# Small experts two steps earlier, one more expert ranked, and two raw slots given up from the first fill, in a one-core routed MoE kernel

## The diff under test

The small steps are 3, 5, ... 25 instead of 5, 7, ... 27 (twelve of them in both). `HEAD` is 3 instead of 4, so 26 experts are ranked instead of 25, step 3's expert comes from the order, and with `FREE_STEP = HEAD` and `GIVEN = {HEAD: 2, ...}` the first two raw slots go over to high parts at pair 16 instead of pair 22, before they have held a load. The rows of step 3 are gathered by the tables by step, which are there only after `pos_made`. That gather stood in iteration 0 of the GpSimd loop and now stands in iteration 1, behind the first scatter and ahead of the gather of step 4. The table `want` of ranks by step is filled to match.

```diff
--- before.py
+++ after.py
@@ -54,9 +54,9 @@
     RAW, SPLIT, XG = 18, 3, 3
     FLIGHT = 4
     H = P // 2
-    FIRST_SMALL, LAST_SMALL, EVERY = 5, 27, 2
+    FIRST_SMALL, LAST_SMALL, EVERY = 3, 25, 2
     SMALLS = (LAST_SMALL - FIRST_SMALL) // EVERY + 1
-    HEAD = 4
+    HEAD = 3
     RANKED = E - HEAD - 3
     LATE, IN_BANKS = 3, 2
     FREE_STEP = HEAD
@@ -661,11 +661,13 @@
             runs = want[:, HEAD:HEAD + EVERY * SMALLS].rearrange("p (i u) -> p i u", u=EVERY)
             nc.gpsimd.iota(want[:, 0:HEAD], [[1, HEAD]], base=RANKED, channel_multiplier=0,
                            allow_small_or_imprecise_dtypes=True)
-            nc.gpsimd.iota(runs[:, :, 0:EVERY - 1], [[EVERY - 1, SMALLS], [1, EVERY - 1]], base=SMALLS,
+            nc.gpsimd.iota(runs[:, :, 1:EVERY], [[EVERY - 1, SMALLS], [1, EVERY - 1]], base=SMALLS,
                            channel_multiplier=0, allow_small_or_imprecise_dtypes=True)
-            nc.gpsimd.iota(runs[:, :, EVERY - 1:EVERY], [[1, SMALLS], [0, 1]], base=0, channel_multiplier=0,
+            nc.gpsimd.iota(runs[:, :, 0:1], [[1, SMALLS], [0, 1]], base=0, channel_multiplier=0,
                            allow_small_or_imprecise_dtypes=True)
-            nc.gpsimd.memset(want[:, E - LATE - 1:E - LATE], float(RANKED - 1))
+            left = E - LATE - HEAD - EVERY * SMALLS
+            nc.gpsimd.iota(want[:, E - LATE - left:E - LATE], [[1, left]], base=RANKED - left, channel_multiplier=0,
+                           allow_small_or_imprecise_dtypes=True)
             nc.gpsimd.iota(want[:, E - LATE:E], [[1, LATE]], base=RANKED + HEAD, channel_multiplier=0,
                            allow_small_or_imprecise_dtypes=True)
             nc.gpsimd.tensor_scalar(apart[:, 0:1], e_col[:], float(E), float(STATIC), ALU.is_ge, ALU.mult)
@@ -721,7 +723,7 @@
             def first_scatter():
 
                 pool.wait_ge(gates_made, 1)
-                put(column(expert(0)), 2)
+                put(column(expert(0)), 1)
                 pool.wait_ge(res_stored, 16 * TILES)
                 pool.wait_ge(y_copied, 1)
                 scatter_rows(dst_now[:], TOKENS - 1)
@@ -747,12 +749,11 @@
                 if s == 1:
                     first_scatter()
                     pool.wait_ge(pos_made, 1)
-                if s < E - XG:
+                    pool.wait_ge(x_turned, 1)
+                    gather_rows(0, src_all[:, column(XG)], TOKENS - 1, H if is_small(XG) else P)
+                if 0 < s < E - XG:
                     pool.wait_ge(x_turned, s + 1)
-                    if s == 0:
-                        gather(XG, 0, 1, src_all[:, column(expert(XG))])
-                    else:
-                        gather_rows(s % XG, src_all[:, column(s + XG)], TOKENS - 1, H if is_small(s + XG) else P)
+                    gather_rows(s % XG, src_all[:, column(s + XG)], TOKENS - 1, H if is_small(s + XG) else P)
                 if 1 < s <= E - LATE:
                     scatter(s - 1)
 
@@ -802,8 +803,8 @@
                 with pool.Fori(0, n) as v:
 
                     pool.wait_ge(x_turned, v + E)
-                    gather(v + E, 0, v * 2 + 3, src_all[:, column(v + E)])
-                    further_scatter(v + E, v * 2 + 4)
+                    gather(v + E, 0, v * 2 + 2, src_all[:, column(v + E)])
+                    further_scatter(v + E, v * 2 + 3)
 
 
         @block.scalar
@@ -1345,7 +1346,7 @@
             def tables_by_step():
 
                 dve.wait_ge(placed, 1)
-                dve.wait_ge(idx_now, 2)
+                dve.wait_ge(idx_now, 1)
                 dve.wait_ge(gate_put, 1)
                 small_cols = slice(FIRST_SMALL, LAST_SMALL + 1, EVERY)
                 V.tensor_copy(src_all[:, 0:E], BOTH_POS[:, 0:E])
```

## The program it belongs to

```python
for i in range(DEPTH):                      # DEPTH = 1
    h = rms_norm(x, norm_mix[i])
    x = x + pool_mixer(h, pool_w[0], pool_scale[0])
    x = x + hier_moe(rms_norm(x, norm_ffn[i]), ...)
return rms_norm(x, norm_final)

# hier_moe ends in grouped_expert_ffn: for every expert e, with the tokens that chose it
g_part, up = jnp.split(xblk @ w_gu[e], 2, axis=-1)      # w_gu[e]: 1024 x 1024
y = (jax.nn.silu(g_part) * up) @ w_dn[e]                # w_dn[e]: 512 x 1024
out = out.at[token].add(y * gate)                       # 1024 tokens x 2 choices
```

## Where the time went without the edit

| what | value |
|---|---|
| time, median of 3 runs | 662.57 us (661.85 to 663.51) |
| the profiled execution | 663.27 us, span 661.5 us |
| PE busy | 622.6 us, 94% |
| DVE busy | 606.2 us, 92% |
| ACT busy | 535.7 us, 81% |
| POOL busy | 157.9 us, 24% |
| chain that ended last | DMA 54%, PE 34%, DVE 5%, ACT 3% |
| DMA of the whole span | 242.83 MB, mean 367 GB/s |

### One profiled run, no edit

One profiled execution on the slowest core, in us unless ns is written; L12 is line 12 of the kernel. 1 busy time (PEld: TensorE's weight loads), 2 busy tenths in 40 slices (PEclk: granted clock), 3 DMA queues, 4 the chain that ended last, 5 costly groups with the idle time before them and its releaser, 6 DMA issues.

```text
span 661.5 us, 9555 instructions
## 1 busy us (share of the span) xinstructions
PE 622.6 (94%) x3460; PEld 526.4 (80%) x3460; DVE 606.2 (92%) x501; ACT 535.7 (81%) x458; POOL 157.9 (24%) x127
## 2 busy tenths in 40 slices
PE   6899989999999999999999999897999989989983
PEld 4799978887888888888888888686877868767872
DVE  5887688989999999999999999897989889998987
ACT  5996626688898989898988988887879688978794
POOL 5000010032222222222222222252225222340311
PEclk9999989999999999999999999999999989989997
DMA  8997769999999999999999999999999999999985
GB/s 293 421 418 278 244 209 374 397 343 302 322 381 404 390 400 393 386 401 374 402 367 401 364 401 366 402 379 392 381 384 386 385 413 384 410 409 400 380 335 211
DMA packets 43637, 242.83 MB, mean 367 GB/s; under 512 B 8184, under 2 KB 9344, under 8 KB 19011
## 3 DMA queue, kind: packets, MB, share of 16 engines
q1 hardware_dynamic: 34322, 220.39, 84.2%
q0 software_dynamic: 9264, 21.79, 12.1%
HBM read 227.19 MB, written 26.21 MB: 383 GB/s over the span
## 4 chain that ended last, share of the span: by engine, by line
DMA 54%; PE 34%; DVE 5%; ACT 3%; issue 2%; SPq 0%; POOL 0%; ACTq 0%; POOLq 0%; DVEq 0%
DMA raw<-in_expert_w_gu 32%; PE psum L1724 19%; DMA raw<-in_expert_w_down 17%; PE psum L1736 3%; PE psum L1652 3%; PE psum L1670 2%; DMA total<-ysb,src_all 2%; PE psum L1638 2%; DMA raw<-total 1%; PE psum L1776 1%; DMA pw_in<-in_pool_w 1%; PE psum L1661 1%; DVE raw L1548 1%; PE psum L1678 1%; PE psum L1787 1%
## 5 line engine op out<-in xcount | busy, mean ns | idle before, releaser
L1210 DVE TENSOR_TENSOR w_lo<-raw,w_hi 128x2048 fp32r<-128x2048 f32 x113 | 255.4, 2284 | 7.8 <-ACT w_hi L884 7.4
L884 ACT ACTIVATE w_hi<-raw 128x2048 fp32r<-128x2048 f32 x113 | 213.5, 1914 | 21.8 <-DMA raw<-in_expert_w_gu 12.8
L1210 DVE TENSOR_TENSOR w_lo<-raw,w_lo 128x2048 fp32r<-128x2048 f32 x79 | 178.5, 2283 | 2.4 <-ACT w_lo L884 2.3
L884 ACT ACTIVATE w_lo<-raw 128x2048 fp32r<-128x2048 f32 x79 | 149.5, 1914 | 13.2 <-DMA raw<-in_expert_w_gu 10.2
L710 POOL DMA_INDIRECT total<-ysb,src_all x28 | 53.5, 1910 | 338.5 <-ACT ysb L979 323.9
L1724 PE MATMUL psum<-w_lo,x_hi 128*128 128x512 f32 x432 | 127.1, 397 | 5.8 <-DVE x_lo L1446 5.8
L1724 PE MATMUL psum<-w_lo,h_hi 128*128 128x512 f32 x376 | 108.3, 395 | 0.5 <-DVE h_lo L1480 0.5
L1724 PEld LDWEIGHTS psum<-w_lo,x_hi 128*128 128x128 f32 x432 | 81.0, 190 | 23.2 <-DVE x_lo L1446 6.7
L696 POOL DMA_INDIRECT xg<-normed,src_all x31 | 78.2, 2523 | 21.5 <-DVE src_all L1305 12.3
L1724 PEld LDWEIGHTS psum<-w_lo,h_hi 128*128 128x128 f32 x376 | 70.9, 190 | 15.5 <-DVE h_lo L1480 0.9
L1736 PE MATMUL psum<-w_lo,x_hi 128*128 128x512 f32 x276 | 74.0, 392 | 0.0
(11 more groups left out here) (208 smaller groups left out, 865.4 us busy)
## 6 DMA issues: line engine op xcount, KB each, us to landing
raw<-in_expert_w_gu SPq DMA_DIRECT2D x128, 1024.0 KB, 10.9
raw<-in_expert_w_down SPq DMA_DIRECT2D x64, 1024.0 KB, 11.8
res<-in_x SPq DMA_DIRECT2D x8, 512.0 KB, 9.7
normed<-nx POOLq DMA_DIRECT2D x8, 512.0 KB, 7.3
total<-res SPq DMA_DIRECT2D x8, 512.0 KB, 8.7
raw<-total SPq DMA_DIRECT2D x8, 512.0 KB, 13.4
out<-raw SPq DMA_DIRECT2D x8, 512.0 KB, 3.9
pw_in<-in_pool_w SPq DMA_DIRECT2D x1, 1024.0 KB, 8.1
```

The source lines that it names most:

```text
L884: nc.scalar.activation(hi_at(s0, j), raw[q][:], ACT.Copy).then_inc(hi_done, 1)
L1210: V.tensor_tensor(w_lo[q][:], raw[q][:], hi_at(s0, j).bitcast(f32), ALU.subtract)\
```

## Measured

The edit cost 1.3% of the run time.

| kernel | median | runs |
|---|---|---|
| before | 662.21 us | 661.69 to 663.51, 4 runs |
| changed | 671.46 us | 670.92 to 672.96, 4 runs |

The changed kernel takes 1.0126 times as long (95% interval 1.0108 to 1.0144): 8.3 us more by this ratio, 9.3 us by the medians. The forecast was 666 us, at most 670.5: the direction held, the size did not.

A forecast was written before the change was run, and what follows sets the result against it. The prediction took TensorE to set the pace before 200 us and the weight stream, at 396 GB/s, to bound the kernel after. Its terms, -6.5 + 5.3 + 4.5 + 0.5, gave about 4 us longer: 666 us, range 661 to 670.5.

The forecast's parts named there:

- the gather comes too late: Step 3 on TensorE: rows there at about 148 to 150 us, turned at 140.13 us, so TensorE stands still about 8 us.
- the turn of the rows ahead of the last two w_gu pairs of step 2: TensorE at 140.13 us: it turns step 3's rows in order, before the last two w_gu pairs of step 2.
- what is lost ahead of 200 us moves the whole stream behind it: Up to 200 us TensorE sets the pace; changes there shift the whole weight stream behind, which runs at 396 GB/s.
- only 4.5 us of that wait stay: During TensorE's wait of about 8 us the DMA engines drain one or two loads, so some 4 to 5 us stay.
- the two loads less ahead: At 100 us two 1 MB loads that went out ahead now wait for TensorE: about 5.3 us lost.
- the better fed stream: From 150 to 200 us a small step 3 and five high slots let loads run through: about 6.5 us saved.
- the late steps: Late in the kernel, with step 27 large again: about 0.5 us added.
- a large step 27 costs 0.5 us at the end: Late steps of the kernel: step 27 being large again adds about 0.5 us.
- a gather into drained queues might land in 5 us: Step 3's gather lands in about 5 us and the stream is better fed: kernel ends at 660 us; chance of faster 0.17.

## Looking back

### Why the direction was right and the size was not

The main cause of the slower kernel is the place of one gather. Step 3's rows went out behind the first scatter, at 139.04 us, and took 9.42 us to land; TensorE wanted them at about 140.5 us and stood still for 7.95 us. Moving only that gather ahead of the scatter, with all the rest of the change kept, gave 662.86 us instead of 671.46: a ratio of 0.9986 (0.9971 to 1.0001) to the kernel before instead of 1.0126. Moving only that gather behind the scatter in the kernel before gave 673.6 us, a ratio of 1.0154 (1.0124 to 1.0184). The forecast was 666 us, between 661 and 670.5.

- **That the gather comes too late: right.** The prediction had TensorE waiting about 8 us; it was 7.95. (It put the turn of the rows ahead of the last two w_gu pairs of step 2; in the timeline 12 matmuls with `x_hi` or `x_lo`, one pair, stand behind it. No term of the sum hangs on this.)
- **That what is lost ahead of 200 us moves the whole stream behind it: right.** Both kernels moved 382 GB/s from 200 us on.
- **That only 4.5 us of that wait stay: wrong, and this is the step that failed.** The prediction said that the DMA engines would work off one or two loads meanwhile and so lose less than TensorE. With the gather moved the change costs 0.9986 - 1 = -0.14%, with it late +1.26%: the late gather costs 1.4% of 662 us, 9.3 us, twice the term. The loads waited for slots, and a slot comes free only when TensorE has finished a pair. The engines did go on from 140 to 150 us, 2.9 MB, but then the queue of SyncE waited for TensorE 12.9 us at a stretch, and they moved 0 GB/s from 150 to 155 us, although TensorE was at work again from 148.5 us. From 100 to 200 us they moved 326 GB/s, and 359 with the gather ahead of the scatter: 3.3 MB, or 8.6 us at 382 GB/s. Of these, 2.5 MB (131 GB/s instead of 377) are the hole from 145 to 155 us and 0.8 MB (375 instead of 393) the stretch from 155 to 200 us. So nothing of the wait was absorbed: TensorE was 8.45 us late at its next turn of gathered rows (165.28 us against 156.83), and the stream was as late as TensorE.
- **The restart was slow, and no term stood for it.** TensorE had run at a granted clock of 1.00 before the wait. In the window from 145 to 150 us it was 0.52, and 0.80 from 150 to 155 us: 0.52 is near the lower of its two levels, 1.2 of 2.4 GHz. The eight transposes took 1.97 us instead of 1.05. From their start to the end of the 24 matmuls behind them it was 8.25 us (148.51 to 156.76), where the kernel before took 6.52 (140.13 to 146.65): the low clock cost TensorE 1.7 us. In the Trainium skill, "TensorE: Matmul & The Clock Gate", Part 1 (The HAM clock gate), an idle array falls back to 1.2 GHz and activity releases it; the trace agrees.
- **That the two loads less ahead and the better fed stream nearly cancel: right, and about right in size, counted in bytes as the prediction did.** The prediction had 5.3 us lost and 6.5 us won. With the gather in time the engines moved 309 GB/s instead of 378 from 100 to 135 us, 6.3 us lost at 382 GB/s, and 393 instead of 331 from 155 to 200 us, 7.3 us won. In the changed kernel it was 5.9 lost (314) and 5.2 won (375), as the late gather cut into the second. With the gather in time the rest of the change came to -0.9 us (interval -1.9 to +0.1), where the prediction had -1.2 and 0.5 for the late steps. By the idle share both terms look smaller, 3.5 and 3.1 us. But a full share is not a full rate: between 170 and 180 us the kernel before moved 345 GB/s at a share of 0.99, and the kernel with the gather in time 396 at 1.02.
- **That a large step 27 costs 0.5 us at the end: not shown.** No run took this alone.
- **That a gather into drained queues might land in 5 us: wrong.** The gather took 9.42 us, behind a scatter that itself took 9.0. In the kernel before, the gather in this place took 11.2 us; it has 128 slots for rows, and this one 64. In the Trainium skill, "DMA: Bandwidth & Descriptors", Anatomy of one DMA — SWDGE (gpsimd) path, a DMA from GpSimd takes about 2.0 us and its bytes over 436 GB/s. For 64 rows of 4 KB, the most that this gather moves, that is an estimate of 2.6 us. The trace does not bear it out for a gather issued while a scatter and loads of 1 MB are under way; three gathers of the changed kernel issued between 95 and 99 us, ahead of the first scatter, landed in 3.6 us (median).

What stays open: the bytes place 8.6 of the 9.3 us that the late gather costs, by one profiled execution of each kernel; the spans of these two, 669.2 and 662.8 us, differ by 6.4 us only, so some 2 us may be spread between executions. The 1.7 us of the low clock are read from the trace; no run kept the clock up through the wait. How the landing time of the gather divides between the scatter ahead of it, the loads beside it and its own rows was not tried either.

### What to carry to other kernels

When a change makes a gather depend on a table that comes later, look up two moments, when the table is there and when the engine behind wants the rows, and issue the gather between them: here they were 129 and 140.5 us, and one scatter in between, which waits for a result of its own, used up the room. A stall of the consumer is not hidden by a deep ring of loads that is already full, because the loads are paid for in slots that the stalled engine frees. Where a kernel ends in a long stretch of transfers at a fixed rate, count what a change ahead of it costs in bytes moved by the start of that stretch. Over the five kernels measured against the one before, this came within 1.1 us of the time, and the idle share within 2.3 us.

### What was not expected of the hardware

Two raw slots more ahead made the wait no cheaper. With the ring of 18 raw slots kept, the late gather made TensorE wait 9.0 us and cost 10.2 us; in the ring of 16 it was 7.95 and 9.3 us. The two losses are within their intervals of each other, and both are longer than the wait. And a small step, with 8 matmuls a pair instead of 12, paid only with the two high slots beside it: with the gather in time but the two slots given a step later, TensorE waited 3.3 us for VectorE's `hid` just ahead of that step, and the kernel took 666.55 us instead of 662.86. That short wait too was followed by a lower granted clock, 0.66 from 150 to 155 us, while behind a wait of 0.84 us, with the slots given at once, it stayed at 1.00.
